# Second layer's output projection: contraction outermost over four slabs, stores behind the loads

**Trace summary.** How to read it: one execution, slowest core, us unless ns; L and a number is a source line. 1 busy time by engine, 2 the same in 40 slices (tenths; PEclk the granted TensorE clock), 3 DMA queues, 4 the chain that set the end, 5 groups by cost and what they waited for, 6 DMA issues and landing times. The chain is left out here.

```text
span 1061.8 us, 14611 instructions; the slowest of 8 cores (1035.3 to 1061.8 us)
## 1 busy us (share of the span) xinstructions
PE 944.0 (89%) x5626; PEld 832.3 (78%) x5626; DVE 670.8 (63%) x967; ACT 540.4 (51%) x1169; POOL 319.2 (30%) x390
## 2 busy tenths in 40 slices
PE   3889967999896999999999999998699978887896
PEld 3889867887785988888888888875699866676675
DVE  5878959866582244444555545554478658989864
ACT  5454427564442454444455545542456457765743
POOL 1322304064943522222233233220012134524300
PEclk9989988999898888888999999996699999999989
DMA  8422037664451100000000001100787687778775
GB/s 256 127 80 71 10 99 198 175 190 137 140 159 40 37 24 21 20 21 21 21 21 21 21 21 33 29 20 0 212 245 241 196 260 251 238 247 272 240 239 194
DMA packets 72213, 128.70 MB, mean 121 GB/s; under 512 B 7760, under 2 KB 20496, under 8 KB 71376
## 3 DMA queue, kind: packets, MB, share of 16 engines
q1 hardware_dynamic: 72144, 127.77, 40.0%
HBM read 126.70 MB, written 1.05 MB: 120 GB/s over the span
## 5 line engine op out<-in xcount | busy, mean ns | idle before, releaser
L130 DVE TENSOR_TENSOR sl_second_w_lo<-ring,sl_second_w_hi 128x1024 fp32r<-128x1024 f32 x136 | 176.6, 1311 | 71.0 <-ACT sl_second_w_hi L123 68.8
L123 ACT ACTIVATE sl_second_w_hi<-ring 128x1024 fp32r<-128x1024 f32 x136 | 142.0, 1056 | 97.8 <-DMA ring<-in_a_w_o 33.4
L142 PE MATMUL la_kv<-la_kv_w_hi,c_hi 128*128 128x256 f32 x512 | 154.6, 302 | 7.0 <-DVE la_kv_w_lo L130 7.0
L144 PE MATMUL la_kv<-la_kv_w_hi,c_lo 128*128 128x256 f32 x512 | 149.5, 292 | 0.0
L143 PE MATMUL la_kv<-la_kv_w_lo,c_hi 128*128 128x256 f32 x512 | 149.5, 292 | 0.0
L152 PE MATMUL q_banks<-q_x_both,q_query_w_hi 128*128 128x384 f32 x320 | 103.4, 389 | 9.3 <-DVE q_x_both L822 6.8
L142 PEld LDWEIGHTS la_kv<-la_kv_w_hi,c_hi 128*128 128x128 f32 x512 | 103.8, 203 | 8.2 <-DVE la_kv_w_lo L130 7.2
L144 PEld LDWEIGHTS la_kv<-la_kv_w_hi,c_lo 128*128 128x128 f32 x512 | 104.0, 203 | 0.0
L143 PEld LDWEIGHTS la_kv<-la_kv_w_lo,c_hi 128*128 128x128 f32 x512 | 104.0, 203 | 0.0
L1023 POOL TENSOR_SCALAR la_r_k<-la_r_k 128x2 f32<-128x2 f32 x64 | 28.2, 440 | 249.7 <-ACT la_k_squares L1149 249.7
L142 PE MATMUL kl_banks<-kl_latent_w_hi,kl_x_hi 128*128 128x288 f32 x256 | 81.9, 320 | 17.3 <-DVE kl_latent_w_lo L130 16.6
(11 more groups left out here) (255 smaller groups left out, 2496.9 us busy)
## 6 DMA issues: line engine op xcount, KB each, us to landing
ring<-in_b_w_in SPq DMA_DIRECT2D x64, 512.0 KB, 5.7
ring<-in_a_w_in SPq DMA_DIRECT2D x40, 512.0 KB, 5.2
ring<-in_a_w_o SPq DMA_DIRECT2D x32, 512.0 KB, 5.5
ring<-in_b_w_o SPq DMA_DIRECT2D x32, 512.0 KB, 5.8
ring<-in_a_w_ukv SPq DMA_DIRECT2D x16, 512.0 KB, 4.3
x_place<-in_x_tiles SPq DMA_DIRECT2D x6, 1024.0 KB, 5.5
ring<-in_a_w_uq SPq DMA_DIRECT2D x16, 384.0 KB, 3.9
kl_raw<-in_a_w_in SPq DMA_DIRECT2D x8, 576.0 KB, 11.3
```

What stands on the lines that cost most here:

```text
L123: self.nc.scalar.activation(hi, raw, ACT.Copy).then_inc(self.hi_made, 1)
L130: self.nc.vector.tensor_tensor(lo, raw, hi.bitcast(F32), ALU.subtract).then_inc(self.lo_made, 1)
L142: nc.tensor.matmul(to, a_hi, b_hi, start=clear, stop=False, skip_group_check=True)
L144: return nc.tensor.matmul(to, a_lo, b_hi, start=False, stop=last, skip_group_check=True)
```

**Starting point.**

| | before |
|---|---|
| median of 3 runs (lowest to highest) | 1066.81 us (1059.24 to 1087.09) |
| span of the profiled execution, slowest core (core 6) | 1061.8 us |
| spans of the 8 cores in it | 1035.3 to 1061.8 us |
| TensorE matmul busy | 944.0 us, 89% |
| VectorE busy | 670.8 us, 63% |
| ScalarE busy | 540.4 us, 51% |
| GpSimd busy | 319.2 us, 30% |
| moved by DMA | 128.70 MB, mean 121 GB/s |
| reads of `b_w_o` (output slabs) | 32 of 512.0 KB, median 5.8 us to landing |

**Reference program.**

```python
def swa_layer(x, norm_g, w_in, q_norm_g, sinks, w_o, k_sh, v_sh, slopes):
    h = rmsnorm(x, norm_g)
    q, gate = jnp.split(h @ w_in, [SW_WIDTH], axis=-1)      # 2048 + 2048 columns
    q = rmsnorm(q.reshape(B, S, SW_HEADS, SW_HEAD_DIM), q_norm_g)
    o = sliding_window_sink_attention(q, k_sh, v_sh, sinks, slopes)
    o = o.reshape(B, S, SW_WIDTH) * jax.nn.silu(gate)
    return x + o @ w_o                                      # w_o: 2048 x 2048
```

**Modification.** The blocks of the four output slabs are walked row block by row block: block b of slab 0, of slab 1, of slab 2, of slab 3, then block b+1. The four slabs are summed at once in banks 1, 3, 2 and 0; the first two are free throughout, the other two are those of the last two gates, so the third and fourth block wait for these. Four staging buffers take the place of two, and all stores are issued behind the last weight read. Number and size of reads, matmuls, evictions and stores stay.

```diff
-        self.plan = [(s, kind, i, b * PER_BLOCK) for s, (kind, i, _, _) in enumerate(self.slabs) for b in range(self.BLOCKS)]
+        in_turn = [s for s, (kind, _, _, _) in enumerate(self.slabs) if kind != "out"]
+        together = [s for s, (kind, _, _, _) in enumerate(self.slabs) if kind == "out"]
+        order = [(s, b) for s in in_turn for b in range(self.BLOCKS)] + [(s, b) for b in range(self.BLOCKS) for s in together]
+        self.plan = [(s, *self.slabs[s][0:2], b * PER_BLOCK) for s, b in order]
...
-            end_of = lambda s: (s + 1) * BLOCKS
+            end_of = lambda s: max(n for n, part in enumerate(plan) if part[0] == s) + 1
...
-            stage = [flat(x[:, :, :])[:, 0:BANK] for x in x_live]
+            stage = [flat(x[:, :, :])[:, 0:BANK] for x in (*x_live, squares, x_sum)]
...
+            OUT_BANKS = (1, 3, 2, 0)
+
             def bank(s):
 
+                if s >= OUT_SLAB:
+                    b = OUT_BANKS[s - OUT_SLAB]
+                    return banks[:, b:b + 1, :]
...
                 def store(i):
                     sp.wait_ge(staged, i + 1)
-                    sp.dma_start(io["out"][:, i * BANK:(i + 1) * BANK], stage[i % 2]).then_inc(stored[i % 2], 16)
+                    sp.dma_start(io["out"][:, i * BANK:(i + 1) * BANK], stage[i]).then_inc(stored[i], 16)
...
-                    if kind == "out" and k == 6 * PER_BLOCK and i >= 1:
-                        store(i - 1)
...
-                store(SUB - 1)
-                for b in range(2):
-                    sp.wait_ge(stored[b], 16 * (SUB // 2))
+                for i in range(SUB):
+                    store(i)
+                for i in range(SUB):
+                    sp.wait_ge(stored[i], 16)
...
-                    if k == 0 and s >= 2:
+                    if k == 0 and 2 <= s < OUT_SLAB:
                         pe.wait_ge(*freed(s - 2))
+                    elif k == 0 and s >= OUT_SLAB + 2:
+                        pe.wait_ge(gate_made, i + 1)
...
                     elif kind == "out":
                         dve.wait_ge(ws.used, end_of(s))
-                        if i >= 2:
-                            dve.wait_ge(stored[i % 2], 16 * (i // 2))
-                        nc.vector.tensor_tensor(stage[i % 2], bank(s)[:, 0, :], x2_rows[:, i * BANK:(i + 1) * BANK], ALU.add)\
+                        nc.vector.tensor_tensor(stage[i], bank(s)[:, 0, :], x2_rows[:, i * BANK:(i + 1) * BANK], ALU.add)\
                             .then_inc(staged, 1)
```

More of the change, by code:

```diff
@@ L1280, in __init__ @@
         self.slabs += [("out", i, w_ob, i * BANK) for i in range(SUB)]
-        self.plan = [(s, kind, i, b * PER_BLOCK) for s, (kind, i, _, _) in enumerate(self.slabs) for b in range(self.BLOCKS)]
-        blocks = [w[:, b * PER_BLOCK:(b + 1) * PER_BLOCK, col:col + BANK] for _, _, w, col in self.slabs for b in range(self.BLOCKS)]
+        in_turn = [s for s, (kind, _, _, _) in enumerate(self.slabs) if kind != "out"]
+        together = [s for s, (kind, _, _, _) in enumerate(self.slabs) if kind == "out"]
+        order = [(s, b) for s in in_turn for b in range(self.BLOCKS)] + [(s, b) for b in range(self.BLOCKS) for s in together]
+        self.plan = [(s, *self.slabs[s][0:2], b * PER_BLOCK) for s, b in order]
+        blocks = []
+        for s, b in order:
+            _, _, w, col = self.slabs[s]
+            blocks.append(w[:, b * PER_BLOCK:(b + 1) * PER_BLOCK, col:col + BANK])
         self.ws = WeightStream(nc, "second_w", keep["ring"], blocks, 7, early=2)
@@ L1340, in build @@
                 sem(n) for n in ("r_halved", "gate_taken", "gate_made", "o_hi_made", "o_split"))
-            staged, stored = sem("staged"), [sem(f"stored{b}") for b in range(2)]
+            staged, stored = sem("staged"), [sem(f"stored{b}") for b in range(SUB)]
             CONSTS = 5
```

**Estimate beforehand.** In the last 65 us, weight reading and the order of waits were taken to bind together, DMA capping the gain near 10 us. Net 6.5 + 2 - 1.5 = 7 us gave 1060 us, range 1050 to 1071.

**Effect.** New time over old: 0.9939, so faster.

The changed kernel took 1055.01 us (median of 20 runs, 1049.31 to 1100.94); the kernel before, in 20 runs beside it, 1062.76 us (1056.23 to 1118.82). The ratio is 0.9939, with a 95% interval of 0.9917 to 0.9961: 0.6% faster, about 6.5 us. The medians take in a few runs in which one die ran at a lower clock; the ratios leave them out.

A forecast was written before the change was run, and what follows sets the result against it.

The forecast's parts named there:

- The first wait goes: 3.5 + 3.0 = 6.5 us: Output slab 0: TensorE's 3.47 us wait for GpSimd's last split goes, plus 3.0 us of lower clock behind it.
- The clock's 3.0 us in that sum: Behind the head-group wait in slab 0: 9 us at granted clock 0.67, worth 3.0 us, counted as regained.
- I count 2 us: Second wait, 4.43 us for a weight split behind a store: up to 4.4 + 2.7 us hangs on it, 2 us counted.
- the 7.19 us landing: Ahead of the second wait: after an eviction at 1032.13 and a store, a load took 7.19 us to land.
- 2.7 us named for the clock behind this stall: Behind the 4.43 us weight-split wait: 19 us at granted clock 0.86, worth 2.7 us.
- The cap near 10 us: Output slabs: 14.6 MB at 304 GB/s take 48 us, plus some 7 us; end near 1052, not 1062.
- 304 GB/s: DMA rate at a share of 0.93 while slabs 1 and 2 run, used as the limit on reads after 997 us.
- the stretch of 151 GB/s at the end: One of two low-rate stretches in the last 65 us, placed where TensorE stood, here 4.43 us for a weight split.
- The added terms: New costs in the output slabs: perhaps 1 us for the last gate's bank, under 1 us for four stores; 1.5 us subtracted.
- The new wait for the last gate: Fourth block of the output stretch: it needs the last gate's bank, costing perhaps 1 us.
- The bunched stores: End of the kernel: four stores close together, under 1 us, since TensorE takes about 1.4 us per block between them.
- The way to the other side: Fourth block: late gate chain stalls TensorE as before, clock falls, weights give nothing back, stores lengthen the end: 1069 us.

**Why the total was right and its largest term was not.**

The kernel before takes 1062.8 us, the changed one 1055.0 us, a ratio of 0.9939 (0.9917 to 0.9961). The forecast was 1060 us from a base of 1066.8 us, a gain of 7 us; measured were about 6.5 us. The gain came out by luck, with its two main terms the wrong way round: one too large by about as much as the other was too small. (Of the 5 us between 1060 and 1055.0 us, 4 us are the base, which was 1062.8 us in the longer series.)

**Main cause, shown.** The gain is the store's wait leaving the queue of the reads. SyncE issues weight reads and stores from one queue, in order. A store waits until its slab is evicted (summed and moved to a staging buffer), and VectorE evicts only behind the splits of the next four blocks. So ahead of the store of slab 1 SyncE stood 4.3 to 5.7 us on all eight cores, and the read behind it went out 3.5 to 5.1 us after its ring slot was free. TensorE then stood 2.5 to 4.7 us for that block, a stall that ended 14 to 15 us after the queue had stopped. The store of slab 2 did the same on a smaller scale: TensorE stood 0.6 to 2.5 us for the last block. With the stores alone put behind the last read, the kernel took 0.9941 of the time of the one before (0.9913 to 0.9969): the whole gain, without the new order of the slabs. With the stores there but SyncE's wait put back at its old place, it took 0.9994 (0.9977 to 1.0012): nothing was left of it that can be told from noise. The stores' traffic and the number of staging buffers are ruled out as the main part by that run, and the order of addresses by a run with only that changed (1.0002, 0.9970 to 1.0034).

**"The first wait goes: 3.5 + 3.0 = 6.5 us": this step failed.** TensorE waited 1.5 to 3.7 us (mean 2.8 us) in slab 0 for the last group of heads, and the prediction counted this wait of the slowest core and the lower clock behind it in full. With only that wait removed, by letting slab 0 multiply by the third head group in place of the fourth, the time was 0.9995 (0.9969 to 1.0021), by the interval a gain of 3.3 us at most. The waits for weight splits were 9.6 us in the mean, against 7.0 us in a version that kept the wait: the time came back there. The overlap was what the prediction had wrong. While TensorE stood for the heads, VectorE got ahead with its splits, so that the first slab was evicted soon after it was summed and the first store held SyncE's queue for only 0.4 to 2.6 us. With the head wait gone, that store held it for 3.4 to 5.4 us, and TensorE stood 1.3 to 6.7 us for the block read behind it. With the stores also moved the removal seemed to pay: both edits together took 0.9921 (0.9890 to 0.9952), some 2 us beyond the stores alone, with overlapping intervals. In the changed kernel even that did not show: at 0.9939 it took no less than the stores alone, and a wait for the last gate stood where the one for the heads had been.

**The clock's 3.0 us in that sum** stood for the lower clock behind the head wait. With only the head wait removed, the granted clock over the output stretch was 0.94, as in the version that changed the addresses alone (0.94); with only the stores moved it was 0.95, and with both 0.97. These are single profiles, but they say that the clock comes back only where the stalls go, the stores' among them. The changed kernel's own profile shows 0.93 before and 0.93 after, but of different make: 4.6 us lost at 0.50 before, 1.7 us at 0.50 and 2.8 us at 0.81 after. The 0.81 lay on the four cores of a die at once, and each of them waited at other moments, so a wait does not explain it. Why it fell into this stretch after the change and not before stays open.

**"I count 2 us" for the stores: right mechanism, too small a size.** The chain around the store and the 7.19 us landing were read rightly, and up to 7.1 us was named; the discount to 2 us assumed a slow landing that would come again. It did: the median landing of these reads was 5.8 us before and 7.5 us after the change on the slowest core. But what the stall hung on was the issue of the read, 5 us late in the queue, and that leaves for good. (Of the 2.7 us named for the clock behind this stall, 0.9 us lay behind the last output matmul, 4 us at 0.78, and could not be won.) The term measured 0.59% of 1053 us, about 6 us (3 to 9 us by its interval). The timeline of SyncE's queue would have told the two apart: the gap between two reads with a store at its end.

**The cap near 10 us held in number.** No median exceeds it; both edits together gave about 8 us. Its rate, 304 GB/s, is not a limit: the same core moved 356 GB/s for 4.8 us. And the stretch of 151 GB/s at the end, taken for a hole beside a stall, was low because only 2 of the 32 reads were still to be issued.

**The added terms.** The new wait for the last gate was put at 1 us; it was 1.2 us in the mean, 1.3 to 3.8 us on four cores. With the fourth slab in a bank that is free earlier it vanished, but the ratio, 0.9932 (0.9903 to 0.9961), does not tell this from nothing, so what the wait costs stays open. The bunched stores were put under 1 us: from the start of the last output matmul to the end it was 5.1 us before and 5.7 us after.

**The way to the other side** was that TensorE would stand as long for the gate as it had for the heads. On the core that is slowest after the change it did, 3.8 us, with a clock of 0.81 over the 9 us around it; but as taking the wait for the heads away had gained nothing by itself, its exchange could not undo what the stores gave.

**What to carry to other kernels.**

Look for waits in the queue that issues prefetches: a store that stands there holds every read behind it until its data is made, and the stall shows on the compute engine many microseconds later, as a slow read. A wait of the compute engine can hide a hold in that queue, so its length is not the gain: take away the hold on the reads first and price the wait after that. Where one engine does both an eviction and the conversion of coming blocks, in list order, the eviction's place in that list sets when everything that waits for it can go on. This last is read from the traces; no run moved the eviction, and none issued the stores from another engine's queue.

**What was unexpected in the hardware's numbers.**

On the slowest core before the change, the hold of 5 us in the queue did not show as a hole in the reads while it lasted: reads under way kept 356 GB/s at a share of 1.01 for 4.8 us, and the rate fell to 170 GB/s only from 1032.1 us on, as the queue moved again.

A granted clock that is equal in two kernels need not have one cause. In the changed kernel's profile all four cores of one die had 0.81 from 1004.3 to 1018.2 us, with DMA shares of 0.93 to 1.00 and TensorE waiting at other moments on each; in the profile before, the same cores had 0.75 to 1.00 in that stretch.
